# Scan decay from running sums fetched as rows, and four narrow products turned round

## Chip, cores and metric

The kernel runs on one core of one Trainium2 chip. The metric is the device time of one execution in microseconds. All arithmetic is fp32. The engines are named as in the profile: PE is TensorE, DVE is VectorE, ACT is ScalarE, POOL is GpSimd and SP is SyncE, which here only issues DMA transfers; ACT issues some too. `SPq`, `ACTq` and the like are the sequencers of these engines, where a DMA's issue is recorded.

## What is computed

A decoder trunk of two layers over 512 tokens of width 1024. Layer 0 mixes with a chunked state-space scan (8 groups of 4 heads, 4 chunks of 128 tokens), layer 1 with sparse attention whose keys an indexer picks; each is followed by a mixture of experts with a router. The part of the scan that the change is about:

```python
A_cs = jnp.cumsum(A, axis=-1)                        # running sums inside a chunk of 128
tril = jnp.tril(jnp.ones((q, q), dtype=bool))
seg = A_cs[..., :, None] - A_cs[..., None, :]        # 128 x 128 differences per head
decay_in = jnp.exp(jnp.where(tril, seg, -jnp.inf))
cb = jnp.einsum('bclgn,bcsgn->bcgls', Cc, Bc)
y_diag = jnp.einsum('bcgjls,bcsgjp->bclgjp', cb[:, :, :, None] * decay_in, Xc)
```

The narrow products are those of the normed tokens `h` (512 x 1024) with few columns:

```python
dt = proj[..., SSD_D_INNER + SSD_CONV_DIM:]          # 32 columns of w_in
g_prob = jax.nn.softmax((t @ w_group + b_group), axis=-1)     # router: 4 columns
e_logits = (t @ w_expert + b_expert)                          # and 16, in both layers
wi = proj[..., DSA_KI_END:]                          # indexer weights, 8 columns
```

## The kernel before

Tokens lie as four tiles of 128 or, transposed as `hT`, as eight blocks of 128 channels by 512 tokens. Each engine has its own instruction list written out by hand, in one order, and waits on semaphores; nothing reorders it. Nearly every PE product goes through one helper at L622, so products are told apart by shape and place.

**Layer 0.** After the norm PE does the dt product (64 records: for each of four token tiles eight matmuls with `hT` as weights and 32 moving columns, two records each), then the projections of group 0, and DVE forms dt, the decay exponents `aa` and their running sums `acs`. The scan then runs over 8 groups of 4 steps (j = 0 to 3, one chunk each). Group g's step on PE is: three transposes (L702), the product of C and B (L706), the **df** matmul (L714), the projection of the next group's x, B and C (L622, eight matmuls 512 wide), the turning of the last step's output (L743), the product with the carried state (L724), four small output matmuls (L727, which wait for DVE's L1548), the state matmul (L735, which waits for POOL's xd), and the projection of z for the next group (L622, 256 wide). At a group's end PE computes a column product with modulation weights (L627).

**Decay before.** POOL multiplies a triangle of ones by `aa` (`triangle`, L524, 128x512). PE multiplies the mask `after` by it into bank 4 (df, L714): that gives the differences of running sums, zero above the diagonal. ACT takes the exponential (L1192) from the bank, and DVE multiplies it by C times B (L1548). POOL's step then does xd (L544), the skip and gate products (L548, L550) and the norm factor (L552, L554).

**SP's queue.** In the scan SP issues, for group g, the weights of group g + 2 (L354, 3 MB in four loads, after PE's last z product of group g), and after PE's column product the modulation weights (L349, 4 MB). After group 0's it also issues four copies of `x` into `slot_rows` in DRAM (L401, 7.5 MB). Ahead of the last group's it issues two slices of the output weights (L376, 2 MB) and two experts (L382 and L386, 6 MB), which wait for the last z product.

**The other narrow products.** Each router (20 columns) and the indexer's wi (8 columns) have the same form as dt: 64 records through L622. Behind each router stands DVE's choice of experts and all of the expert work; behind wi the indexer. The router's weights and biases are loaded by four DMAs that ACT issues (L1229 to L1232) ahead of the norm.

Of the kernel before, what the change touches and what calls it, by code (L numbers as in the profile page):

```python
# [18 lines left out]
F32 = mybir.dt.float32  # L19
I32 = mybir.dt.int32  # L20
ALU = mybir.AluOpType
# [3 lines left out]
P = 128  # L25
# [10 lines left out]
G = 8  # L36
# [38 lines left out]
    "xn_stored": 16, "rt_in": 64, "pe_rt": 1, "d_g": 1, "d_e": 1, "a_r": 2, "d_m": 1, "pe_rank": 1, "d_r": 1,  # L75
# [16 lines left out]
CREDIT = ("pe_df", "pe_st", "pe_yt", "d_bt", "a_ex", "a_yn", "a_ye", "d_skip", "d_cb", "d_w", "d_y", "d_st", "d_mu",  # L92
# [3 lines left out]
def build(nc, t):  # L96
    with ExitStack() as ctx:
# [57 lines left out]
        bank = [ctx.enter_context(nc.psum_tensor(f"bank{i}", [P, 512], F32)) for i in range(8)]  # L155
        xn_dram = [nc.dram_tensor(f"xn_rows{l}", (SEQ, D), F32, kind="Internal").ap() for l in range(2)]
# [8 lines left out]
        after = sb("after", [P, P])  # L165
        before = sb("before", [P, P])
        causal = sb("causal", [P, P])
        ones = sb("ones", [P, P])
        iota = sb("iota", [P, P])
# [53 lines left out]
        tria = [cv(JH, P) for _ in range(2)]  # L223
# [4 lines left out]
        dtb, alog, dsk = cv(HEADS), cv(HEADS), cv(HEADS)  # L228
        prow, brow = th[0][:, 0:P], th[1][:, 0:P]
# [3 lines left out]
        gn_w = [cv(2) for _ in range(2)]  # L233
        yss, yrs = cv(1), cv(1)
# [14 lines left out]
        rtw = mv(KD, NG + NE)  # L249
# [38 lines left out]
        wiw = av(KD, IH)  # L288
# [58 lines left out]
        def _(sp):  # L347
# [104 lines left out]
            sp.dma_start(wiw, dsa_in[:, :, OFF_WI:OFF_WI + IH]).then_inc(sem("wqi_in"), 16)  # L452
# [25 lines left out]
        def _(pool):  # L478
# [8 lines left out]
            mask(after, 1.0, 0.0, ALU.is_gt, 1)  # L487
# [32 lines left out]
            def triangle(g, j, m):  # L520

                if due(m - 1):
                    pool.wait_ge(sem("pe_df"), count("pe_df", m - 1))
                pool.tensor_tensor(tria[j % 2], rep(upto[:], JH), bc(aa[:, j, bass.DynSlice(g * JH, JH)], P),  # L524
                                   ALU.mult).then_inc(sem("p_tri"), 1)
# [4 lines left out]
            triangle(0, 0, 0)  # L530
# [25 lines left out]
            def group(g, par, last):  # L556
                if not last:
# [4 lines left out]
                    params(g + 1, 1 - par)  # L562
                for j in range(NT):
                    step(g, j, par, last)
# [54 lines left out]
        def _(pe):  # L619
# [31 lines left out]

            pe.wait_ge(sem("consts"), 1)
# [37 lines left out]
            def scan_in(g, par, j):  # L690
# [17 lines left out]
                pe.wait_ge(sem("p_tri"), m + 1)  # L708
                if due(m):
                    pe.wait_ge(sem("a_ex"), count("a_ex", m))  # L710
                turned_ys = m if j == 0 else m - 1
                if due(turned_ys):
                    pe.wait_ge(sem("a_ye"), count("a_ye", turned_ys))
                pe.matmul(bank[4][:], after[:], tria[j % 2].rearrange("p h l -> p (h l)"), start=True, stop=True  # L714
                          ).then_inc(sem("pe_df"), 1)
# [39 lines left out]
            project_z(0, 0, 1)  # L755
            for j in range(2, NT):
# [56 lines left out]
            def moe(l):  # L813
# [5 lines left out]
                pe.wait_ge(sem(f"rt_in.{l}"), count(f"rt_in.{l}", 64))  # L819
                for tt in range(NT):  # L820
                    for k in range(KD):
                        last = mm(bank[4][:, tt * 20:(tt + 1) * 20], hT[:, k, tt * P:(tt + 1) * P], rtw[:, k], k, KD)
                last.then_inc(sem(f"pe_rt.{l}"), 1)
# [134 lines left out]

            for j in range(5):
# [6 lines left out]
            for tt in range(NT):  # L966
                for k in range(KD):
                    last = mm(bank[2][:, tt * IH:(tt + 1) * IH], hT[:, k, tt * P:(tt + 1) * P], wiw[:, k], k, KD)
            last.then_inc(sem("pe_wi"), 1)
# [135 lines left out]
        def _(act):  # L1105
# [18 lines left out]

            act.dma_start(ccol[:], t["c"][0].rearrange("(p k) -> p k", k=KD)).then_inc(sem("c_in"), 16)
# [15 lines left out]
            norm(0)  # L1141
            act.wait_ge(sem("d_v"), 1)
# [34 lines left out]
            act.drain().then_inc(sem("a_dec"), 1)  # L1177
            conv_tanh(0, 0)
# [44 lines left out]
            def moe(l):  # L1223
# [6 lines left out]
                act.dma_start(rtw[:, :, NG:], t["moe_w_expert"][l].rearrange("(p k) n -> p k n", k=KD)).then_inc(s, 16)  # L1230
# [5 lines left out]
                norm(i)  # L1236
# [663 lines left out]
```

## Time and profile before

| | us |
|---|---|
| median of three runs (1619.45, 1621.27, 1623.92) | 1621.27 |
| profiled execution | 1625.61 |
| its span in the profile | 1623.4 |
| PE busy in the span | 1324.4 (82%) |
| DVE busy | 662.0 (41%) |
| ACT busy | 317.9 (20%) |
| POOL busy | 210.9 (13%) |

The page sums one execution; the timeline and the chain of waits show single stretches. In a timeline a row joins neighbouring instructions of one engine and kind: start, busy time, engine, line, tiles, and in brackets the idle time before it and what ended that. The scan runs from 137 to about 600 us, its group 1 begins at 197, group 2 at 257 (SP's rows mark them), group 3 at 317 and the last at 557. The stretch shown as a steady group is that from 317 on.

### The profile page before, as it was taken

How to read it: one execution, taken by the hardware profiler on the slowest of the kernel's cores; microseconds unless marked ns; L12 is line 12 of the kernel's file. 1: busy time of each engine (PE TensorE's matmuls, PEld its weight loads, DVE VectorE, ACT ScalarE, POOL GpSimd, SP SyncE). 2: the span in 40 equal slices, each digit the busy share in tenths (PEclk: the TensorE clock that was granted, in tenths of full speed). 3: DMA queues.
4: the chain of work that ended last, by engine and by line, in shares of the span. 5: the costliest groups of instructions: out<-in, count | busy, mean ns of one | idle time of the engine just before them, and what ended most of it. 6: DMA issues, size and time to landing. Idle time of an engine off the chain costs nothing.

```text
span 1623.4 us, 14670 instructions
## 1 busy us (share of the span) xinstructions
PE 1324.4 (82%) x4858; PEld 744.2 (46%) x4858; DVE 662.0 (41%) x1327; ACT 317.9 (20%) x768; POOL 210.9 (13%) x299
## 2 busy tenths in 40 slices
PE   0589999999999969986697992997879996497792
PEld 0555666666666644445332341453344445233340
DVE  1534665675675644023221224056824322322123
ACT  1012222222223210010111111111135531011110
POOL 1001332332233330000100002001010000000002
PEclk9989999999999959995798996978879997698896
DMA  9502195135232265316499927200062007399944
GB/s 346 180 1 78 45 331 181 57 124 181 81 100 104 107 261 203 154 53 261 155 390 426 425 93 235 104 1 1 0 152 108 1 1 291 136 389 426 423 175 183
DMA packets 95752, 282.50 MB, mean 174 GB/s; under 512 B 16272, under 2 KB 49216, under 8 KB 79424
## 3 DMA queue, kind: packets, MB, share of 16 engines
q1 hardware_dynamic: 76160, 241.22, 39.5%
q0 software_dynamic: 6048, 22.02, 3.7%
q10 hardware_dynamic: 13472, 18.35, 3.1%
q8 instruction: 38, 0.62, 0.2%
q14 instruction: 34, 0.28, 0.0%
HBM read 261.65 MB, written 27.79 MB: 178 GB/s over the span
## 4 chain that ended last, share of the span: by engine, by line
PE 57%; issue 21%; DVE 6%; DMA 6%; POOL 3%; ACT 2%; DVEq 2%; SPq 1%; POOLq 1%; ACTq 1%
PE bank L622 46%; DMA wts<-in_moe_w 4%; PE bank L627 2%; PE bank L714 1%; SPq L382 1%; PE bank L727 1%; DVE work L1404 1%; PE bank L844 1%; PE bank L1029 1%; POOL work L612 1%; POOL work L601 1%; ACT xn L1355 1%; PE bank L1042 1%; PE bank L637 1%; ACTq L1231 1%
## 5 line engine op out<-in xcount | busy, mean ns | idle before, releaser
L622 PE MATMUL bank<-wts 128*128 128x512 f32 (+1 forms) x1280 | 467.0, 521 | 6.4 <-DVE work L1404 5.5
L622 PE MATMUL bank<-wts,work 128*64 128x512 f32 (+1 forms) x1120 | 383.4, 618 | 35.9 <-DMA wts<-in_moe_w 15.9
L622 PEld LDWEIGHTS bank<-wts 128*128 128x128 f32 x1280 | 250.0, 196 | 215.7 <-issue 195.4
L622 PEld LDWEIGHTS bank<-wts,work 128*64 128x64 f32 (+1 forms) x1120 | 148.9, 169 | 251.6 <-issue 237.9
L1404 DVE SCALAR_TENSOR_TENSOR work<-work,bank 128x256 f32<-128x256 f32 x58 | 24.4, 420 | 227.8 <-ACT work L1258 217.4
L622 PE MATMUL bank<-work 128*64 128x512 f32 (+2 forms) x304 | 102.8, 594 | 17.3 <-DVEq L1684 15.6
L1108 ACT ACTIVATE work<-bank 128x512 f32<-128x512 f32 (+1 forms) x115 | 60.1, 539 | 268.1 <-PE bank L622 234.4
L1404 DVE SCALAR_TENSOR_TENSOR work<-work 128x512 f32<-128x512 f32 (+5 forms) x129 | 100.4, 779 | 26.8 <-ACT work L1155 13.1
L1404 DVE SCALAR_TENSOR_TENSOR wts<-wts,cond 128x1024 f32<-128x1024 f32 x75 | 96.8, 1290 | 4.7
L582 POOL DMA_INDIRECT work<-xn_rows,work x26 | 24.8, 956 | 381.4 <-PE bank L844 275.1
L622 PE MATMUL bank<-xn,work 128*64 128x512 f32 (+1 forms) x96 | 51.0, 693 | 21.0 <-DMA work<-in_moe_w 14.7
L637 PE MATMUL bank<-ident,xn 128*128 128x128 f32 x128 | 27.7, 377 | 45.5 <-DVE xn L1429 37.0
L1258 ACT ACTIVATE work<-bank 128x256 f32<-128x256 f32 x26 | 10.0, 384 | 270.4 <-PE bank L622 270.4
L622 PEld LDWEIGHTS bank<-work 128*64 128x64 f32 (+1 forms) x304 | 38.0, 172 | 49.2 <-issue 30.2
L1249 ACT ACTIVATE work<-bank,modcol,acol 128x128 f32<-128x128 f32 x104 | 39.2, 457 | 69.5 <-PE bank L844 57.0
L548 POOL TENSOR_TENSOR work<-work 128x256 f32<-128x256 f32 x32 | 28.2, 882 | 188.9 <-DVE work L1558 124.5
L1115 ACT ACTIVATE xn<-x_res 128x1024 f32<-128x1024 f32 x16 | 16.8, 1051 | 166.3 <-DVE x_res L1603 119.1
L622 PE MATMUL bank<-work,wts 128*128 128x20 f32 (+2 forms) x256 | 45.4, 338 | 2.8 <-DVE wts L1437 1.8
L622 PEld LDWEIGHTS bank<-work,wts 128*128 128x128 f32 x256 | 45.2, 280 | 3.8 <-DVE wts L1437 3.3
L1729 DVE TENSOR_TENSOR work<-bank,work 128x512 f32<-128x512 f32 x26 | 18.0, 692 | 68.6 <-PE bank L622 68.6
L637 PEld LDWEIGHTS bank<-ident,xn 128*128 128x128 f32 x128 | 21.4, 209 | 52.0 <-DVE xn L1429 37.6
L1834 DVE CUSTOM_DVE_ANT_0 xn<-bank,work 128x128 f32<-128x128 f32 (+3 forms) x64 | 27.6, 488 | 42.2 <-PE bank L1029 42.1
(191 smaller groups left out, 1408.0 us busy)
## 6 DMA issues: line engine op xcount, KB each, us to landing
wts<-in_moe_w SPq DMA_DIRECT2D x90, 1024.0 KB, 20.9
wts<-in_ada_w SPq DMA_DIRECT2D x10, 4096.0 KB, 13.7
work<-in_moe_w SPq DMA_DIRECT2D x24, 1024.0 KB, 21.5
wts<-in_ssd_w_in SPq DMA_DIRECT2D x16, 1024.0 KB, 9.7
slot_rows<-work ACTq DMA_DIRECT2D x26, 512.0 KB, 7.8
xn<-in_moe_w SPq DMA_DIRECT2D x12, 1024.0 KB, 21.8
wts<-in_ssd_w_in SPq DMA_DIRECT2D x16, 512.0 KB, 13.3
wts<-in_ssd_w_out SPq DMA_DIRECT2D x8, 1024.0 KB, 5.0
```

The lines of the kernel that those rows point to most:

```text
L382: sp.dma_start(w13[s][:, i], src).then_inc(sem(f"exp13_{s}.{l}"), 16)
L548: pool.tensor_tensor(yb, yb, skip, ALU.add)
L582: pool.indirect_dma_start(xg[b % 2], None, xn_dram[l], bass.IndirectOffsetOnAxis(ap=idx[:, b:b + 1], axis=0)).then_inc(sem(f"gath{l}_{b % ...
L622: return pe.matmul(out, lhsT, rhs, start=(k == 0), stop=(k == n - 1))
L627: last = pe.matmul(bank[7][:, GC + at + k:GC + at + k + 1], rows[:, k:D:KD], ones[:, 0:1], start=True, stop=True)
L637: last = pe.transpose(bank[k % 2][:, tt * P:(tt + 1) * P], xn[:, tt, k:D:KD], ident[:])
L1108: return act.activation(out, in_, ACT.Copy)
L1115: act.activation(xn[:, tt], x[:, tt], ACT.Square, accum_out=ssq[:, i, tt:tt + 1]).then_inc(sem(f"n_sq.{i}"), 1)
L1249: act.activation(xgT[par][:, 4 + k, :], bank[1][:, k * P:(k + 1) * P], ACT.Identity, bias=modcol[:, 3 * i, 4 + k:5 + k], scale=acol[:, i, ...
L1404: return dve.scalar_tensor_tensor(out=out, in0=a, scalar=s, in1=b, op0=op0, op1=op1)
L1729: dve.tensor_tensor(yo[par][:, 0:512], bank[6][:], gatebc[:, 0:512], ALU.mult)
L1834: dve.tensor_tensor_reduce(out=Sm[u % 2][:, i, 0:w], in0=bank[i][:, 0:w], in1=sel[:, tt, 0:w], scale=HD ** -0.5, scalar=-3e38, op0=ALU.add ...
```

## The change

It does two things. First, the differences of running sums no longer come from PE. PE transposes `acs` once, ACT copies it and stores it to DRAM (`decay_rows`). For each group and step SP loads the 4 x 128 sums of the group's heads as one row of 2 KB into all 128 partitions (`load_sums`, 256 KB in SBUF, into one of two tiles `seg`), after the exponential of two steps before. POOL subtracts each partition's own sum, and takes the minimum with zero (`differences`, two instructions of 128x512). ACT's exponential reads that tile. `triangle`, `after` and df are gone. Entries on the other side of the diagonal become exp(0) and are masked by C times B, as before. Second, a narrow product has the weights (32 columns) as the stationary operand and all 512 tokens moving: eight matmuls on four strips of 32 columns in turn; ACT copies the 128 x 512 partial sums, and four matmuls with a matrix `fold` of stacked identities add the four strips and turn the result. The router's weights are padded to 32 columns by one more DMA; wi takes the 32 columns that end with its own 8.

```diff
+            def load_sums(g, j):
+                m = g * NT + j
+                if m > 1:
+                    sp.wait_ge(sem("a_ex"), count("a_ex", m - 1))
+                sp.dma_start(seg[j % 2].rearrange("p h l -> p (h l)"),
+                             row_bc(acs_dram[j, g * JH:(g + 1) * JH, :].rearrange("h l -> (h l)"), JH * P)).then_inc(sem(f"sums_in{j % 2}"), 16)
+            sp.wait_ge(sem("sums_stored"), 16)
+            load_sums(0, 0)
+            load_sums(0, 1)
             def ssd_loads(g, par, last):
                 if not last:
                     sp.wait_ge(sem("pe_z"), g * NT + NT)
                     load_group(g + 2, par)
+                for j in range(NT):
+                    if j < 2 or g < G - 1:
+                        load_sums(g + j // 2 if j >= 2 else g, (j + 2) % NT)
                 sp.wait_ge(sem("pe_ad"), g + 1)
                 load_ada(g + 3, ada[0], sem("ada_in"))
...
-                pool.tensor_tensor(tria[j % 2], rep(upto[:], JH), bc(aa[:, j, bass.DynSlice(g * JH, JH)], P),
-                                   ALU.mult).then_inc(sem("p_tri"), 1)
+            def group_sums(gn, par):
+                pool.tensor_copy(gacs[par], acs[:, :, bass.DynSlice(gn * JH, JH)])
+                pool.drain()
+            def differences(g, j, par):
+                pool.wait_ge(sem(f"sums_in{j % 2}"), g * 32 + 16 * (j // 2) + 16)
+                at = bc(gacs[par][:, j], P)
+                pool.tensor_tensor(seg[j % 2], seg[j % 2], at, ALU.subtract)
+                pool.drain()
+                pool.tensor_scalar(seg[j % 2], seg[j % 2], 0.0, None, ALU.min).then_inc(sem("p_seg"), 1)
...
                 if not (last and j == NT - 1):
                     if j < NT - 1:
-                        triangle(g, j + 1, m + 1)
+                        differences(g, j + 1, par)
                     else:
-                        triangle(g + 1, 0, m + 1)
+                        differences(g + 1, 0, 1 - par)
...
-                pe.wait_ge(sem("p_tri"), m + 1)
-                pe.matmul(bank[4][:], after[:], tria[j % 2].rearrange("p h l -> p (h l)"), start=True, stop=True
-                          ).then_inc(sem("pe_df"), 1)
...
-                pe.wait_ge(sem("a_ex"), count("a_ex", m + (2 if j < NT - 1 else 1)))
+                if due(m):
+                    pe.wait_ge(sem("a_ye"), count("a_ye", m))
...
+            pe.wait_ge(sem("d_cs"), 1)
+            pe.transpose(bank[4][:, 2 * P:3 * P], acs.rearrange("p c h -> p (c h)"), ident[:]).then_inc(sem("pe_cs"), 1)
...
+            act.wait_ge(sem("pe_cs"), 2)
+            copy(acsT, bank[4][:, 2 * P:3 * P])
+            act.drain()
+            act.dma_start(acs_dram.rearrange("c h l -> (c h) l"), acsT).then_inc(sem("sums_stored"), 16)
...
-                    act.wait_ge(sem("pe_df"), count("pe_df", m + 1))
+                    act.wait_ge(sem("p_seg"), m + 1)
-                    act.activation(decay.rearrange("p h l -> p (h l)"), bank[4][:], ACT.Exp).then_inc(sem("a_ex"), 1)
+                    act.activation(decay, seg[j % 2], ACT.Exp).then_inc(sem("a_ex"), 1)
...
+            def narrow(parts_bank, w):
+                for k in range(KD):
+                    cols = slice(32 * (k % 4), 32 * (k % 4) + 32)
+                    last = pe.matmul(parts_bank[cols, :], w[:, k, :], hT[:, k, :], start=(k < 4), stop=(k >= 4))
+                last.then_inc(sem("pe_parts"), 1)
+            def narrow_sum(n, out, parts, cols):
+                pe.wait_ge(sem("a_parts"), n)
+                width = cols.stop - cols.start
+                for tt in range(NT):
+                    last = pe.matmul(out[:, tt * width:(tt + 1) * width], parts[:, tt * P:(tt + 1) * P], fold[:, cols],
+                                     start=True, stop=True)
+                return last
...
-            for tt in range(NT):
-                for k in range(KD):
-                    last = mm(bank[3][:, tt * HEADS:(tt + 1) * HEADS], hT[:, k, tt * P:(tt + 1) * P], dtw[:, k], k, KD)
-            last.then_inc(sem("pe_dt"), 1)
+            narrow(bank[5], dtw)
+            narrow_sum(1, bank[3], dt_parts, slice(0, HEADS)).then_inc(sem("pe_dt"), 1)
...
+                narrow(bank[6], rtw)
+                narrow_sum(2 + 2 * l, bank[4], rt_parts, slice(0, NG + NE)).then_inc(sem(f"pe_rt.{l}"), 1)
...
+            narrow(bank[3], wiw)
             for j in range(5):
...
+                if j == 1:
+                    narrow_sum(3, bank[2], wi_parts, slice(32 - IH, 32)).then_inc(sem("pe_wi"), 1)
...
+            def parts_out(n, parts, parts_bank):
+                act.wait_ge(sem("pe_parts"), n)
+                copy(parts, parts_bank[:]).then_inc(sem("a_parts"), 1)
...
+                act.dma_start(rtw[:, :, NG + NE:], t["moe_w_expert"][l].rearrange("(p k) n -> p k n", k=KD)[:, :, 0:32 - NG - NE]).then_inc(s, 16)
```

SP's queue of DMA issues around group 1. Before, from the modulation weights and the `slot_rows` copy of group 0 through the weights that group 1 asks for to the next modulation weights:

```order
L349 DMA wts<-in_ada_w 128x8x1024
L401 DMA slot_rows<-in_x 32x16384 x3
L401 DMA slot_rows<-in_x 32x12288
L354 DMA wts<-in_ssd_w_in 128x8x256
L354 DMA wts<-in_ssd_w_in 128x8x128 x2
L354 DMA wts<-in_ssd_w_in 128x8x256
L349 DMA wts<-in_ada_w 128x8x1024
```

And the same place now (`work<-decay_rows` are the sums):

```order
L355 DMA wts<-in_ada_w 128x8x1024
L422 DMA slot_rows<-in_x 32x16384 x3
L422 DMA slot_rows<-in_x 32x12288
L360 DMA wts<-in_ssd_w_in 128x8x256
L360 DMA wts<-in_ssd_w_in 128x8x128 x2
L360 DMA wts<-in_ssd_w_in 128x8x256
L378 DMA work<-decay_rows 128x512 x4
L355 DMA wts<-in_ada_w 128x8x1024
```

The four loads of sums (for steps 2 and 3 of the group and 0 and 1 of the next) stand behind all of these weights.

SP's queue at the last group, before (output weights L376, experts L382 and L386):

```order
L376 DMA wts<-in_ssd_w_out 128x2x1024 x2
L382 DMA wts<-in_moe_w 128x2048 x2
L386 DMA wts<-in_moe_w 128x2048
L382 DMA wts<-in_moe_w 128x2048 x2
L386 DMA wts<-in_moe_w 128x2048
L349 DMA wts<-in_ada_w 128x8x1024
```

And now:

```order
L355 DMA wts<-in_ada_w 128x8x1024
L397 DMA wts<-in_ssd_w_out 128x2x1024 x2
L403 DMA wts<-in_moe_w 128x2048 x2
L407 DMA wts<-in_moe_w 128x2048
L403 DMA wts<-in_moe_w 128x2048 x2
L407 DMA wts<-in_moe_w 128x2048
L378 DMA work<-decay_rows 128x512 x2
```

The last two loads of sums, for its steps 2 and 3, come behind the output weights and both experts.

POOL's step inside a group, before: triangle for the next step, xd (L544), skip and gate products, norm factor.

```order
L524 TENSOR_TENSOR work<-upto,work 128x512
L543 REGISTER_ALU
L544 ISA
L544 TENSOR_TENSOR work<-work 128x256
L546 REGISTER_ALU
L548 TENSOR_TENSOR work<-work 128x256
L550 TENSOR_TENSOR work<-work 128x256
```

And now, with L549 the subtraction, L551 the minimum and L571 xd:

```order
L547 REGISTER_ALU
L549 TENSOR_TENSOR work<-work 128x512
L551 TENSOR_SCALAR work<-work 128x512
L570 REGISTER_ALU
L571 ISA
L571 TENSOR_TENSOR work<-work 128x256
L573 REGISTER_ALU
L575 TENSOR_TENSOR work<-work 128x256
L577 TENSOR_TENSOR work<-work 128x256
```

One multiplication of 128x512 has become two operations, ahead of xd as the triangle was, and the first of them waits for a load.

## Rows read from the trace of the kernel before

**Rows 1.** Page, part 4: the chain that ended last, by engine and by line.

```profile
PE 57%; issue 21%; DVE 6%; DMA 6%; POOL 3%; ACT 2%; DVEq 2%; SPq 1%; POOLq 1%; ACTq 1%
PE bank L622 46%; DMA wts<-in_moe_w 4%; PE bank L627 2%; PE bank L714 1%; SPq L382 1%; PE bank L727 1%; DVE work L1404 1%; PE bank L844 1%; PE bank L1029 1%; POOL work L612 1%; POOL work L601 1%; ACT xn L1355 1%; PE bank L1042 1%; PE bank L637 1%; ACTq L1231 1%
```

**Rows 2.** Windows, the scan: from:to, length, busy of each engine, PEclk, DMA share, GB/s.

```profile
120.00:600.00 480.00, 460.76 (x1719) 302.21 (x1717) 295.07 (x471) 129.47 (x307) 141.08 (x204) 0.94 0.39 135
```

**Rows 3.** Timeline of PE, narrow products: start, us, operation (dt, router, wi, router).

```profile
70.92 11.89 PE L622 MATMUL bank<-work,wts 128*128 128x32 f32 x64 [0.96 <-ACT wts L1122]
...
749.24 11.02 PE L622 MATMUL bank<-work,wts 128*128 128x20 f32 x64 [0.92 <-DVE wts L1437]
...
1052.01 9.94 PE L622 MATMUL bank<-work,wts 128*128 128x8 f32 x64
...
1365.33 12.56 PE L622 MATMUL bank<-work,wts 128*128 128x20 f32 x64 [0.92 <-DVE wts L1437]
```

**Rows 4.** Timeline: a half-width product of 16 matmuls, and ACT's copy of 128x512.

```profile
801.52 7.09 PE L622 MATMUL bank<-wts,work 128*64 128x512 f32 x32 [1.67 <-DVEq L1712]
...
341.02 0.60 ACT L1108 ACTIVATE work<-bank 128x512 f32<-128x512 f32 x1 [6.27 <-PE bank L622]
```

**Rows 5.** Chain of waits, group 1: start, us, what (L714 is df).

```profile
198.43 1.71 PE bank L714 x2
200.13 8.24 PE bank L622 x16
...
213.70 0.86 PE bank L714 x2
214.56 6.87 PE bank L622 x16
...
235.19 0.70 DVE work L1548
```

**Rows 6.** Windows behind dt and behind wi; the granted clock is third from the end.

```profile
84.00:88.00 4.00, 4.00 (x7) 1.58 (x6) 3.12 (x10) 0.43 (x2) 0.00 (x0) 0.66 0.01 2
...
1068.00:1072.00 4.00, 4.00 (x8) 1.55 (x6) 2.89 (x9) 0.66 (x2) 0.00 (x0) 0.50 0.01 2
```

**Rows 7.** Timeline, ACT's queue ahead of the second router: issue of a bias load.

```profile
1345.69 12.13 ACTq L1231 DMA_DIRECT2D work<-in_moe_b_group  x1
```

**Rows 8.** Timeline, one steady group from 333 to 348 us.

```profile
333.68 0.83 DVE L1404 SCALAR_TENSOR_TENSOR xn<-work 128x512 f32<-128x512 f32 x1
...
338.78 0.61 POOL L544 TENSOR_TENSOR work<-work 128x256 f32<-128x256 f32 x1 [4.82 <-DVE work L1536]
...
342.31 0.65 PE L735 MATMUL bank<-work 128*128 128x256 f32 x2
...
347.46 1.04 POOL L524 TENSOR_TENSOR work<-upto,work 128x512 f32<-128x512 f32 x1
...
347.77 1.27 DVE L1404 SCALAR_TENSOR_TENSOR xn<-work 128x512 f32<-128x512 f32 x1 [0.37 <-ACT work L1161]
```

**Rows 9.** Windows where the scan's weights have drained; the last two numbers are DMA.

```profile
242.00:244.00 2.00, 2.00 (x6) 0.92 (x5) 1.67 (x2) 1.18 (x3) 1.05 (x2) 1.00 0.13 44
...
339.00:340.00 1.00, 1.00 (x4) 0.41 (x3) 0.91 (x3) 0.00 (x0) 0.39 (x1) 1.00 0.05 16
...
588.00:590.00 2.00, 2.00 (x8) 1.71 (x9) 1.62 (x5) 0.00 (x0) 0.77 (x1) 0.50 0.04 16
```

**Rows 10.** Timeline of SP: issues of weight loads (start, us of issue).

```profile
199.84 37.35 SPq L354 DMA_DIRECT2D wts<-in_ssd_w_in  x4
...
317.68 15.38 SPq L354 DMA_DIRECT2D wts<-in_ssd_w_in  x4
...
567.05 1.24 SPq L386 DMA_DIRECT2D wts<-in_moe_w  x1
```

**Rows 11.** Timeline: PE's state matmul of group 1, DVE's state update of the last.

```profile
222.75 0.65 PE L735 MATMUL bank<-work 128*128 128x256 f32 x2
...
578.86 0.42 DVE L1567 TENSOR_TENSOR work<-work,bank 128x256 f32<-128x256 f32 x1
```

More of the change, by code:

```diff
@@ L74 @@
     "pe_gate": 2, "d_gate": 2, "x_up": NT,
[L75 removed]
+    "xn_stored": 16, "rt_in": 80, "pe_rt": 1, "d_g": 1, "d_e": 1, "a_r": 2, "d_m": 1, "pe_rank": 1, "d_r": 1,
     "pe_idx": 1, "d_idx": 1, "over_ids": 1,
@@ L90 @@
 }
-CREDIT = ("pe_df", "pe_st", "pe_yt", "d_bt", "a_ex", "a_yn", "a_ye", "d_skip", "d_cb", "d_w", "d_y", "d_st", "d_mu",
+CREDIT = ("pe_st", "pe_yt", "d_bt", "a_ex", "a_yn", "a_ye", "d_skip", "d_cb", "d_w", "d_y", "d_st", "d_mu",
           "d_ad", "p_y")
@@ L155, in build @@
         bank = [ctx.enter_context(nc.psum_tensor(f"bank{i}", [P, 512], F32)) for i in range(8)]
+        acs_dram = nc.dram_tensor("decay_rows", (NT, HEADS, P), F32, kind="Internal").ap()
         xn_dram = [nc.dram_tensor(f"xn_rows{l}", (SEQ, D), F32, kind="Internal").ap() for l in range(2)]
@@ L164, in build @@
         upto = sb("upto", [P, P])
-        after = sb("after", [P, P])
         before = sb("before", [P, P])
@@ L168, in build @@
         ones = sb("ones", [P, P])
+        fold = sb("fold", [P, 32])
         iota = sb("iota", [P, P])
@@ L222, in build @@
         btok, cbm = cv(P), cv(P)
-        tria = [cv(JH, P) for _ in range(2)]
+        seg = [cv(JH, P) for _ in range(2)]
         dtw = xd.rearrange("p (k h) -> p k h", h=HEADS)
@@ L228, in build @@
         dtb, alog, dsk = cv(HEADS), cv(HEADS), cv(HEADS)
+        dt_parts = cacc[1]
         prow, brow = th[0][:, 0:P], th[1][:, 0:P]
@@ L233, in build @@
         gn_w = [cv(2) for _ in range(2)]
+        gacs = [cv(NT, JH) for _ in range(2)]
+        acsT = xd[:, 0:P]
         yss, yrs = cv(1), cv(1)
@@ L248, in build @@
         gatebc = mv(D)
-        rtw = mv(KD, NG + NE)
+        rtw = mv(KD, 32)
+        rt_parts = yo[0][:, 0:SEQ]
         rtb = mv(NG + NE)
@@ L287, in build @@
         rel = [oT[1][:, 4 * i:4 * i + 4, :].rearrange("p a b -> p (a b)") for i in range(2)]
-        wiw = av(KD, IH)
+        wiw = av(KD, 32)
+        wi_parts = qkn[:, 0:SEQ]
         wi = av(NT, IH)
@@ L486, in _ @@
             mask(upto, 1.0, 0.0, ALU.is_ge, -1)
-            mask(after, 1.0, 0.0, ALU.is_gt, 1)
             mask(before, 1.0, 0.0, ALU.is_gt, -1)
@@ L529, in _ @@
             pool.wait_ge(sem("d_dt"), 1)
-            triangle(0, 0, 0)
+            group_sums(0, 0)
+            differences(0, 0, 0)
             def step(g, j, par, last):
@@ L562, in group @@
                     params(g + 1, 1 - par)
+                    group_sums(g + 1, 1 - par)
                 for j in range(NT):
@@ L817, in moe @@
                 hT_ready(i)
[L819 to L823, printed above, removed]
+                pe.wait_ge(sem(f"rt_in.{l}"), count(f"rt_in.{l}", 80))
+                narrow(bank[6], rtw)
+                narrow_sum(2 + 2 * l, bank[4], rt_parts, slice(0, NG + NE)).then_inc(sem(f"pe_rt.{l}"), 1)
                 pe.wait_ge(sem(f"d_m.{l}"), count(f"d_m.{l}", 1))
@@ L965, in _ @@
                 last.then_inc(sem("pe_qi"), 1)
[L966 to L969, printed above, removed]
+                if j == 1:
+                    narrow_sum(3, bank[2], wi_parts, slice(32 - IH, 32)).then_inc(sem("pe_wi"), 1)
             pe.wait_ge(sem("a_qi"), 5)
@@ L1141, in _ @@
             norm(0)
+            parts_out(1, dt_parts, bank[5])
             act.wait_ge(sem("d_v"), 1)
@@ L1236, in moe @@
                 norm(i)
+                parts_out(2 + 2 * l, rt_parts, bank[6])
                 act.wait_ge(sem(f"d_g.{l}"), count(f"d_g.{l}", 1))
@@ L1308, in _ @@
             norm(2)
+            parts_out(3, wi_parts, bank[3])
             for j in range(5):
@@ L1457, in first_pieces @@
                     ada_out(n).then_inc(sem("d_ada"), 1)
+            dve.wait_ge(sem("consts"), 1)
+            red(fold[:], ident[:].rearrange("p (g e) -> p e g", e=32), ALU.add)
             dve.wait_ge(sem("a_c"), 1)
@@ L1622, in moe @@
                 dve.wait_ge(sem(f"pe_rt.{l}"), count(f"pe_rt.{l}", 1))
-                dve.wait_ge(sem(f"rt_in.{l}"), count(f"rt_in.{l}", 64))
+                dve.wait_ge(sem(f"rt_in.{l}"), count(f"rt_in.{l}", 80))
                 tt_(lg, bank[4][:, 0:80].rearrange("p (t e) -> p t e", e=20), rep(rtb, NT), ALU.add)
```

12 lines of the change are left out of this document (2 added, 10 removed).

## The prediction

> **What bounds the kernel now.** I read the chain that ended last first: 57% of the span is TensorE (PE), 46% the one helper line L622 through which nearly all products go [rows 1]. So what PE no longer has to do counts in full where the chain runs through PE, and nothing elsewhere. The table by stage shows where that is: from 120 to 600 us, the scan, PE is busy 460.76 of 480 us [rows 2]. One df matmul or one stall there is worth what it lasts. The other place is the four narrow products: 64 small matmuls in a row, each row of the timeline 9.94 to 12.56 us long, with everything behind them waiting [rows 3].
>
> I work against the profiled execution (1625.6 us with its 1623.4 us span). It lies 4.3 us above the median of 1621.3, so differences are added to the median.
>
> **Narrow products turned round.** Removed: 11.89 us (dt), 11.02 and 12.56 (the two routers), 9.94 (wi) [rows 3]. Added for each: eight 512-wide matmuls with 32 weight columns on four column strips in turn, one ScalarE (ACT) copy, four small matmuls with the fold matrix. No row has four strips at once. The nearest above is the half-width product: 16 matmuls of 64 columns, two side by side, in 7.09 us [rows 4], so 0.44 each and 3.5 for eight. If four strips gain in proportion to two, it is 6.87 us for eight full-width ones [rows 5] over four, 1.7 to 1.8. I take 2.3, nearer to the proportional end, since the half-width row already gains its whole factor of two. The hop is 0.6 us for a 128x512 copy [rows 4], with 0.3 us for the two hand-overs (my estimate): 0.9. The fold is 8 records (two to a matmul) of the kind of which the router's 64 take 11.0 us, partly at half clock [rows 3]: 0.17 each there, 1.4 for eight at most; at full clock I take 1.0. Sum 4.2.
>
> The Trainium skill, "TensorEngine Tiling (Array Packing)", section Theoretical Speedup, gives up to 4x for a dimension of at most 32. No run here shows it; by it the eight matmuls would be at the lower end and the four products together some 2.4 us cheaper than I put them (an estimate).
>
> Gains. dt: 11.9 - 4.2 = 7.7. After dt the granted clock is 0.66 between 84 and 88 us while wide products already run [rows 6]: half rate from their start at 82.6 (70.92 + 11.89, less the overlap) to about 86.7, 2.1 us lost. The fall came within dt's 12 us; with 4 us in its place I take it to be gone (bound: 0). Router of layer 0: 11.0 - 4.2 = 6.8. wi: its eight matmuls stand ahead of the wide query loop and its copy is hidden under that loop's first two products; only 2.3 and 0.8 of fold count: 9.9 - 3.1 = 6.8. Router of layer 1: 12.6 - 4.2, less what the padding costs. The padding is one more DMA of 1024 small pieces on ACT's queue, behind L1231, whose issue alone took 12.13 us on the path to the norm [rows 7]; I take 1.5 (bounds 0.5 and 3): 6.9. The loads behind the routers are issued when PE has used the weights before, so what follows moves along. Sum of gains: 9.8 + 6.8 + 6.8 + 6.9 = **30.3 us**.
>
> **The scan without df.** 32 matmuls go. At full clock one is 0.86 us, at the start of a group, where the clock is half, 1.71 [rows 5]. For j = 1 and j = 3 the 0.86 counts in full, as PE is what runs. For j = 0 I take 1.1, since part of the half-clock time is taken by the next matmuls instead. Between j = 1 and j = 2 the chain runs over VectorE (DVE): it ends with the decay product, L1548, at 235.19 us [rows 5], behind which PE's L727 comes. There df is hidden and the gain is nothing. Here the change even costs: GpSimd (POOL) had one 128x512 operation per step and gets two, and it disturbs DVE: the same DVE operation is 0.83 us alone and 1.27 beside POOL's L524 [rows 8]. I charge the second operation 0.6 us (0.44 from that row, a little more for the other DVE work; bounds 0 and 1). A group whose sums come in time gains 1.1 + 0.86 - 0.6 + 0.86 = 2.2.
>
> By the Trainium skill, "SBUF - State Buffer", section Who interferes with whom, DVE and GpSimd share a port pair under an exclusive lock, whichever came first holding it. The 1.27 against 0.83 agrees, and the rule speaks against this change: an operation moves from PE, which needs no such port, to POOL.
>
> **When the sums arrive.** This decides it. In each step POOL now first does the differences for the next step, which wait for the 256 KB of sums, and then xd, for which PE's L735 waits; behind L735 stands all of PE. The sums are issued by SyncE (SP) on the queue that carries the weights, and the sums for steps 2 and 3 of a group come after that group's weights (the order excerpts of SP). They can't land before the weights ahead have drained. From the DMA share of the windows, that is 242.3 us in group 1 (0.13 of 242 to 244), 339.05 in the steady group (0.05 of 339 to 340), 588.1 in the last (0.04 of 588 to 590) [rows 9]. The issue rows fit: in group 1 SP needed 37.35 us to issue four weight loads behind the 7.5 MB slot_rows copy, against 15.38 in the steady one, and in the last group the experts' last load is issued at 567.05 [rows 10]. To the drain I add 1.5 us: 0.8 for 256 KB at 338 GB/s (44 at a share of 0.13, the first of [rows 9]), the rest for the landing (estimate). Then POOL needs 1.04 for the subtraction (as L524), 0.14 for the drain, 0.65 for the minimum (bounds 0.61 and 1.04, POOL's 256- and 512-column rows), 0.61 for xd [rows 8]: 2.5 with a hand-over.
>
> - Group 1: PE's L735 of step 1 runs at 222.75 now [rows 11]. After: 242.3 + 1.5 + 2.5 + 0.1 = 246.4, so +23.7. PE then starts again at half clock, as at a group's start, where eight wide matmuls took 8.24 instead of 6.87 [rows 5]; with the small ones 2.4. Steps 2 and 3: +0.6 - 0.86. Sum **+25.8**.
> - Groups 2 to 5: L735 at 339.05 + 4.0 = 343.05 against 342.31 [rows 8], +0.7; this has used up the gains of j = 0 and 1. Steps 2 and 3: -0.3. **+0.5 each, +2.0** (bounds -1.3 and +1.5 each).
> - Groups 0 and 6: nothing large ahead of the sums. **-2.2 each, -4.4.**
> - Last group: the sums for step 2 stand behind 2 MB of output weights, 6 MB of experts and 4 MB of modulation weights. L735 of step 1 ends by 588.1 + 1.5 + 2.5 + 0.1 = 592.2, DVE's state update L1567 1.0 later, 593.2, against 578.86 [rows 11]: **+14.3**.
> - Transpose, copy and store of the sums in the prologue: PE gets one transpose and a wait that VectorE has met by then; +0.5.
>
> Scan: 25.8 + 2.0 - 4.4 + 14.3 + 0.5 = **+38.2 us**. Net 38.2 - 30.3 = +7.9, on the median **1629 us**.
>
> **Rivals.**
> (A) The covers hold: strips run four at once (1.8 for eight, -2.0 in all), the clock no longer falls in wi, so that the projections behind it, at 0.50 from 1068 to 1072 us [rows 6], win 2.0, and POOL's second operation costs DVE nothing (-3.6 over six groups). 7.9 - 7.6 = 0.3: 1622 us. For it: the half-width row gains its full factor. Against it: the 1.27 us row.
> (B) The sums come in time everywhere, because their packets are not held behind the weights. Then no stall remains, seven groups gain 2.2, and the total is -30.3 - 15.4 + 0.5 = -45: 1576 us. For it: 256 KB is little. Against it: SP's issues wait in order, and 37.35 us of issue [rows 10] say that the queue was full. It decides from the point where the sums of group 1 land before about 220 us, 2.5 ahead of L735.
> (C) Slower still: strips overlap only in pairs (+4.8), the minimum takes POOL 1.04 us (+0.4 in six groups, 2.4), and PE's waits in groups 2 to 5 drop the clock, eight matmuls losing 1.4 each time (5.6). Sum +12.8: 1642 us. For it: [rows 5] show half clock after a group's own pause. Against it: in groups 2 to 5 the wait is the 0.7 us by which xd is late and what df leaves free, under 3 us in all.
> That df was not on PE's path at all (the change doesn't shorten the scan anywhere) costs the main case 4 to 5 us more and lies inside its range.
>
> **How the numbers follow.** About 0.3% of the time, 4.9 us, is what a measurement of this kernel can tell from no change: faster is under 1616.4, slower over 1626.1. The main case has 0.53 and reaches from 1618 to 1637, since the stalls are read from drained queues to about 3 us and the strips from bounds 1.2 us apart, four times. A has 0.17, C 0.14, B or a half of it (one of the two stalls absent, 1604 to 1614) 0.16. The range 1604 to 1642 leaves out B whole and the end of C. Faster: 0.16 from B, 0.06 from A's better end. Same: 0.11 of A, 0.17 of the main case. Slower: 0.36 of the main case and C, 0.50.
>
> **What the profile after would show.** The narrow products as eight-matmul rows of about 2.3 us; granted clock 1.00 at 84 to 88 us; no df; in groups 1 and 7 a wait of 20 and more, and some 14 us, of PE for POOL's xd, and of POOL for the sums' DMA; in groups 2 to 5 one short wait. If there is no wait of POOL for that DMA, the forecast is wrong on its main term, and B is right; if the eight matmuls take 3.5 us or more, the gains are short by some 5 us.

## The result, and the profile after

The changed kernel takes 1631.3 us (median of five runs, 1629.6 to 1635.7) against 1623.8 us for the kernel before in the same comparison. The ratio is 1.0058, with a 95% interval of 1.0037 to 1.0079: slower by about half a per cent. The forecast was 1629 us on a median of 1621.3, a ratio of 1.0049, and slower. The profiled run is the longest of the five (1635.7 us), so its 1633.9 us of span stand some 4 us above the typical one.

The first line of the page and the chain by engine, which answer to [rows 1]:

```profile
PE 1269.1 (78%) x4635; PEld 698.5 (43%) x4635; DVE 665.1 (41%) x1328; ACT 320.2 (20%) x773; POOL 265.1 (16%) x337
PE 47%; issue 27%; DVE 6%; DMA 6%; POOL 5%; POOLq 3%; ACT 2%; DVEq 2%; SPq 1%; ACTq 1%
```

PE works 55 us less than before (1324.4), and yet the kernel is slower. PE's share of the chain fell from 57% to 47%, POOL and its sequencer went from 4% to 8%, and "issue" from 21% to 27%. The scan's window shows where PE stands still (compare [rows 2], where PE was busy 460.76 us):

```profile
120.00:600.00 480.00, 414.68 (x1571) 279.17 (x1570) 281.86 (x445) 122.55 (x291) 176.40 (x224) 0.91 0.43 146
```

The lists of waits of PE and of POOL from 100 to 640 us (line and what it waited for: us in all, times, longest) name it (here and below `...` marks lines left out):

```profile
PE bank L769 <- POOL work L571: 58.4, 6, 26.8
...
POOL work L549 <- DMA work<-decay_rows: 106.6, 7, 31.9
```

L769 is the state matmul (L735 before), L571 is xd, L549 the subtraction. POOL waits for the sums seven times: 14.3 us for the first load, ahead of the scan's first matmul, and six times inside the scan, 92.4 us, each time with PE behind it. SP's timeline has the reason: each group's sums (L378) are issued when the four weight loads (L360) have been.

```profile
181.90 0.55 SPq L355 DMA_DIRECT2D wts<-in_ada_w  x1
...
185.10 37.07 SPq L360 DMA_DIRECT2D wts<-in_ssd_w_in  x4
222.22 33.04 SPq L378 DMA_DIRECT2D work<-decay_rows  x4
268.61 0.55 SPq L355 DMA_DIRECT2D wts<-in_ada_w  x1
...
330.38 0.55 SPq L355 DMA_DIRECT2D wts<-in_ada_w  x1
...
572.18 0.56 SPq L355 DMA_DIRECT2D wts<-in_ada_w  x1
...
584.17 2.33 SPq L378 DMA_DIRECT2D work<-decay_rows  x2
632.23 0.56 SPq L355 DMA_DIRECT2D wts<-in_ada_w  x1
```

The load of modulation weights (L355) is a group's mark: it is issued when PE has ended the group before. The same marks before:

```profile
196.65 0.54 SPq L349 DMA_DIRECT2D wts<-in_ada_w  x1
...
257.77 0.54 SPq L349 DMA_DIRECT2D wts<-in_ada_w  x1
...
317.10 0.54 SPq L349 DMA_DIRECT2D wts<-in_ada_w  x1
...
555.73 0.54 SPq L349 DMA_DIRECT2D wts<-in_ada_w  x1
...
601.08 0.55 SPq L349 DMA_DIRECT2D wts<-in_ada_w  x1
```

From mark to mark group 1 now takes 268.61 - 181.90 = 86.7 us, group 2 takes 61.8 and the last group 60.1. Before, these were 61.1, 59.3 and 45.4; the issues behind them are those of [rows 10].

In the steady group, which begins at 330.38, the timeline shows the chain of one late row of sums:

```profile
353.78 1.04 POOL L549 TENSOR_TENSOR work<-work 128x512 f32<-128x512 f32 x1 [8.66 <-DMA work<-decay_rows]
...
354.98 1.54 POOL L551 TENSOR_SCALAR work<-work 128x512 f32<-128x512 f32 x1 [0.16 <-issue]
356.49 0.61 POOL L571 TENSOR_TENSOR work<-work 128x256 f32<-128x256 f32 x1
...
357.34 0.67 PE L769 MATMUL bank<-work 128*128 128x256 f32 x2 [3.58 <-POOL work L571]
357.85 5.30 PE L650 MATMUL bank<-wts 128*128 128x256 f32 x16
```

The sums are there 23.4 us after the mark, POOL needs 3.3 us to the end of xd, and PE has waited 3.58 us. The z product behind it takes 5.30 us instead of the 3.62 of other steps: the granted clock is 0.51 from 358 to 360 us, 0.64 to 362, and 1.00 again from there, so a part of it runs at half rate.

The narrow products, which answer to [rows 3] and [rows 6]: the eight turned matmuls of dt, the four fold matmuls, and the clock behind dt and behind wi.

```profile
71.60 1.92 PE L684 MATMUL bank<-wts,work 128*32 128x512 f32 x16 [0.96 <-ACT wts L1155]
74.23 1.08 PE L692 MATMUL bank<-fold,work 128*128 128x32 f32 x8 [0.71 <-ACT work L1141]
...
84.00:88.00 4.00, 4.00 (x10) 1.71 (x10) 0.74 (x3) 0.00 (x0) 0.00 (x0) 1.00 0.00 0
...
1060.00:1064.00 4.00, 4.00 (x11) 1.78 (x10) 0.00 (x0) 0.00 (x0) 0.00 (x0) 1.00 0.00 0
```

dt takes 3.7 us from its first matmul to the end of the fold, where it took 11.89, and the granted clock stays at 1.00 behind it and behind wi (whose eight matmuls start at 1041.34 here).

Over the whole kernel, in us from the two profiles:

| stretch | before | after | change | forecast |
|---|---|---|---|---|
| to the first scan matmul | 137.3 | 126.3 | -11.0 | -9.3 |
| groups 0 and 6 | 118.6 | 112.2 | -6.4 | -4.4 |
| group 1 | 61.1 | 86.7 | +25.6 | +25.8 |
| groups 2 to 5 | 238.7 | 246.9 | +8.3 | +2.0 |
| last group | 45.4 | 60.1 | +14.7 | +14.3 |
| from there to the end | 1022.3 | 1001.7 | -20.6 | -20.5 |
| span | 1623.4 | 1633.9 | +10.5 | +7.9 |

### The profile page after: what moved, and what is told of

Read it like the earlier page. It is cut to its first block, busy times and chain, and to the rows that moved or that the text cites. A ratio compares the mean times of both kernels' runs of the same rounds, so it can differ in the third digit from the quotient of the medians.

```text
span 1633.9 us, 14320 instructions
## 1 busy us (share of the span) xinstructions
PE 1269.1 (78%) x4635; PEld 698.5 (43%) x4635; DVE 665.1 (41%) x1328; ACT 320.2 (20%) x773; POOL 265.1 (16%) x337
## 4 chain that ended last, share of the span: by engine, by line
PE 47%; issue 27%; DVE 6%; DMA 6%; POOL 5%; POOLq 3%; ACT 2%; DVEq 2%; SPq 1%; ACTq 1%
PE bank L650 38%; DMA wts<-in_moe_w 4%; PE bank L655 2%; POOLq L576 1%; SPq L403 1%; POOLq L550 1%; PE bank L878 1%; ACT xn L1401 1%; DVE work L1450 1%; POOL work L577 1%; PE bank L1062 1%; POOL work L629 1%; PE bank L665 1%; POOL work L640 1%; DVE wts L1450 1%
## 5 line engine op out<-in xcount | busy, mean ns | idle before, releaser
L650 PE MATMUL bank<-wts 128*128 128x512 f32 (+1 forms) x1280 | 474.0, 528 | 4.7 <-DVE work L1450 4.7
L769 PE MATMUL bank<-work 128*128 128x256 f32 x48 | 18.0, 460 | 58.4 <-POOL work L571 58.4
L549 POOL TENSOR_TENSOR work<-work 128x512 f32<-128x512 f32 x32 | 36.0, 1125 | 107.9 <-DMA work<-decay_rows 106.6
L551 POOL TENSOR_SCALAR work<-work 128x512 f32<-128x512 f32 x32 | 52.6, 1644 | 5.1 <-issue 5.1
```

What stands on the lines that cost most here:

```text
L549: pool.tensor_tensor(seg[j % 2], seg[j % 2], at, ALU.subtract)
L551: pool.tensor_scalar(seg[j % 2], seg[j % 2], 0.0, None, ALU.min).then_inc(sem("p_seg"), 1)
L650: return pe.matmul(out, lhsT, rhs, start=(k == 0), stop=(k == n - 1))
L769: pe.matmul(bank[7][:, 0:GC], btok, xd, start=True, stop=True).then_inc(sem("pe_st"), 1)
```

## The experiments

**One half at a time.** The first two runs split the change; their edits are given in words. The narrow products alone:

```diff
-            narrow products as 64 records of hT as weights
+            narrow(...), parts_out(...), narrow_sum(...)
             triangle, after, df as before
```

> The kernel before with the four narrow products turned round and the decay still by triangle and df. Theory (the narrow products gain on PE's path, the decay part loses): between the two profiles the scan starts 11.0 us earlier and the stretch behind it is 20.6 us shorter, so 31.6 us less than before: ratio 0.9805, about 1591 us. Rival (part of the shorter tail belongs to the decay part, for example through DMA traffic): only dt and the products' own durations, under 25 us, ratio above 0.985.

Measured: 1590.8 us, ratio 0.9791 (0.9762 to 0.9819). And the decay alone:

```diff
             narrow products as before
-            triangle(g, j, m); df matmul
+            load_sums(g, j); group_sums, differences
```

> The kernel before with the running sums fetched as rows and the narrow products as they were. Theory: the groups change as between the two profiles (-3.7, +25.6, +2.4, +1.6, +2.4, +1.8, -3.2, +15.3), 42 us more than before: ratio 1.026, about 1664 us; group 1 lasts some 87 us and group 7 some 60. Rival (the losses come from the narrow part's use of the clock or of ACT): below 1.015.

Measured: 1665.9 us, ratio 1.0268 (1.0232 to 1.0304). On PE's list of waits the same line stands as in the changed kernel, which had 58.4:

```profile
PE bank L751 <- POOL work L567: 59.5, 6, 26.9
```

Both theories hold. By the ratios, on a median of 1622.0, -33.9 and +43.5 us make +9.6, and the whole change +9.4. The intervals of the halves are some 5 us to either side, so within that the halves add up.

**What the sums of group 1 wait for.** Here only the place of the 7.5 MB copy is changed.

```diff
-                if g == 0:
+                if g == G - 1:
                     for n in range(0, OVER * P, SEQ):
                         sp.dma_start(y_dram[...], ...)
```

> The changed kernel with the 7.5 MB copy into slot_rows issued behind the last group's sums instead of after group 0, nothing else moved. Theory (sums wait behind what SP issued before): group 1 falls from 86.7 us to the 62 of groups 2 to 5, group 7 stays at 60, total 24 us less, about 1607 us, ratio 0.990. Rival (the sums are late because of the weights' wait on PE or of seg coming free, not of the bytes ahead): group 1 stays above 80 us.

Measured: 1618.1 us, ratio 0.9972 (0.9949 to 0.9994). SP's marks, and a new wait of PE:

```profile
181.26 0.55 SPq L355 DMA_DIRECT2D wts<-in_ada_w  x1
244.42 0.55 SPq L355 DMA_DIRECT2D wts<-in_ada_w  x1
...
PE bank L650 <- DMA wts<-in_ssd_w_out: 6.9, 1, 6.9
```

Group 1 falls to 63.2 us, near its neighbours' 61.5 to 63.6, so what its stall had beyond theirs was the copy's, as the theory said. The total did not follow all the way (13 us instead of 24). 6.9 us of the rest are this wait: in its new place the copy holds up the output weights after the scan. The remaining 4 us are not explained. The last group stays at 61.2.

**Another queue.** ACT issues the load itself behind the exponential that frees the tile (the new lines are shortened).

```diff
-                for j in range(NT):
-                    if j < 2 or g < G - 1:
-                        load_sums(g + j // 2 if j >= 2 else g, (j + 2) % NT)
...
                     act.activation(decay, seg[j % 2], ACT.Exp).then_inc(sem("a_ex"), 1)
+                    if j < 2 or not last:
+                        act.wait_ge(sem("a_ex"), count("a_ex", m + 1))
+                        act.dma_start(seg[j % 2]..., sums of step j + 2).then_inc(sem(f"sums_in{j % 2}"), 16)
```

> The changed kernel with the sums loaded by ACT's own queue, right behind the exponential that frees the tile, instead of SP's. Theory (queue order alone makes them late): no wait of POOL for the sums over 2 us, groups 0 to 6 each 56 to 57 us like groups 0 and 6 of the changed kernel, group 7 about 45: narrow part's -31.6 and seven times -3.3, about 1568 us, ratio 0.966. Rival (the transfers are slow beside 4 and 3 MB of weights whichever queue issues them): waits stay in groups 1 to 5 and 7, and the total lies above 1590. Second rival (POOL's two operations, 2.9 us a step, are a bound of their own): no waits for sums but groups of 59 us and more, about 1588.

Measured: 1578.2 us, ratio 0.9732 (0.9701 to 0.9764). SP's marks, POOL's wait for sums in the whole scan, and the landing of the sums that ACT issued in group 1 (from 182 to 232 us):

```profile
181.51 0.54 SPq L355 DMA_DIRECT2D wts<-in_ada_w  x1
248.25 0.54 SPq L355 DMA_DIRECT2D wts<-in_ada_w  x1
305.62 0.54 SPq L355 DMA_DIRECT2D wts<-in_ada_w  x1
...
POOL work L546 <- DMA work<-decay_rows: 26.4, 3, 13.9
...
DMA to landing us min/median/max: 9.5/11.8/22.9
```

Of the three waits the 13.9 us is that for the first load, ahead of the scan; inside the scan 11.0 us are left in group 1 and 1.5 in the last group. Groups 2 to 6 take 57.0 to 57.6 us and the last 46.8: the place behind the weights on SP's queue is what made them late, and the second rival (59 us and more) falls too. Group 1 is the miss, with 66.7 us. There a row of sums took up to 22.9 us to land although nothing stood ahead of it on ACT's queue.

**The copy's pieces.** The same, with the copy split into two column halves (eight DMAs instead of four), which makes its pieces 2 KB rows instead of long contiguous stretches of DRAM.

```diff
-                        sp.dma_start(y_dram[a:b, :], x[0:rows, :])
+                        for c in range(2):
+                            sp.dma_start(y_dram[a:b, c * 512:(c + 1) * 512], x[0:rows, c * 512:(c + 1) * 512])
```

> The run with the sums on ACT's queue, and the 7.5 MB copy issued as column halves (rows of 2 KB) in place of whole stretches. In the run with ACT's queue alone group 1 still took 66.7 us against 57.5 of its neighbours, and POOL waited 11 us for sums there. Theory (long contiguous pieces of the copy hold up the small rows of another queue): group 1 falls to 58, about 1569 us, ratio 0.967. Rival (14.5 MB share the engines with the sums whatever their pieces): group 1 stays at 65 or more, 1578.

Measured: 1571.1 us, ratio 0.9700 (0.9669 to 0.9730). Marks, and the landings of the same stretch:

```profile
181.45 0.54 SPq L355 DMA_DIRECT2D wts<-in_ada_w  x1
239.60 0.54 SPq L355 DMA_DIRECT2D wts<-in_ada_w  x1
296.58 0.54 SPq L355 DMA_DIRECT2D wts<-in_ada_w  x1
...
DMA to landing us min/median/max: 5.2/9.3/9.6
```

Group 1 falls to 58.2 us, and the sums land in at most 9.6 us. The trace's DMA records have the pieces: in the run before, the copy went in 128 records of 64 and 48 KB, each 1.8 to 4.1 us long (median 2.7); now nearly all of SP's records from 196 to 210 us are 2 KB, median 0.08 us. In those 14 us 49 rows of sums moved before and 128 now, beside 4.90 MB on SP's queue before and 4.20 now. So it was in the main the length of the copy's pieces. The Trainium skill, "DMA: Bandwidth & Descriptors", section Queues, rings and completion order, says that a DMA engine changes between queues only at the end of a packet; 22.9 against 9.6 us agrees with it, though no run here shows whether one record of the trace is one such packet. If the 128 rows of a load are spread evenly over the 16 engines and each row waits for one piece, eight waits of 2.7 us make some 22 us (an estimate from these records). This is the fastest version: some 58 us less than the changed kernel by their ratios (0.9700 and 1.0058) and 15 less than the narrow products alone (0.9791), 20 by the medians.

**POOL's second operation.** With SP's order left as it is, POOL adds a mask tile to the rows and ACT subtracts the own sum as the exponential's bias, so that one 128x512 operation of POOL is left.

```diff
-                pool.tensor_tensor(seg[j % 2], seg[j % 2], at, ALU.subtract)
-                pool.drain()
-                pool.tensor_scalar(seg[j % 2], seg[j % 2], 0.0, None, ALU.min).then_inc(sem("p_seg"), 1)
+                pool.tensor_tensor(seg[j % 2], seg[j % 2], rep(past_neg[:], JH), ALU.add).then_inc(sem("p_seg"), 1)
...
-                    act.activation(decay, seg[j % 2], ACT.Exp).then_inc(sem("a_ex"), 1)
+                    for h in range(JH):
+                        last_h = act.activation(decay[:, h], seg[j % 2][:, h], ACT.Exp, bias=gacs[par][:, j, h:h + 1])
+                    last_h.then_inc(sem("a_ex"), 1)
```

> The changed kernel, SP's order as it is, with one POOL operation a step instead of two: POOL adds a mask tile (0 or a large negative number) to the rows, and ACT's exponential, in four pieces of 128x128, subtracts the partition's own sum as its bias. Theory (POOL's minimum, 1.73 us instead of the 0.65 forecast, stands between the late sums and xd): groups 1 to 5 and 7 each 1.9 us shorter and, where PE's wait drops below about 2 us, 1 more from the clock: 11 to 16 us less than the changed kernel, 1616 to 1620. Rival (POOL is covered): within 4 us of the changed kernel's 1631.

Measured: 1620.1 us, ratio 0.9997 (0.9972 to 1.0022), below the changed kernel by 11 us as medians go and by 10 as ratios go. PE's wait for xd:

```profile
PE bank L770 <- POOL work L572: 50.6, 6, 25.1
```

That is 7.8 us less in six waits, 1.3 each. Two pairs from PE's timeline, the state matmul with its wait and the z product behind it, in groups 3 and 4:

```profile
353.04 0.67 PE L770 MATMUL bank<-work 128*128 128x256 f32 x2 [2.33 <-POOL work L572]
353.55 3.62 PE L651 MATMUL bank<-wts 128*128 128x256 f32 x16
...
411.63 0.67 PE L770 MATMUL bank<-work 128*128 128x256 f32 x2 [2.53 <-POOL work L572]
412.14 5.30 PE L651 MATMUL bank<-wts 128*128 128x256 f32 x16
```

Here the z product took 3.62 us at a granted clock of 1.00 behind the wait of 2.33 us, and 5.30 us at 0.68 behind that of 2.53. Of groups 2 to 5 two have the 3.62 us now, where the changed kernel had 4.77 to 5.30 in all four. The theory holds at its lower end. Then the same on top of the fastest version:

```diff
             sums on ACT's queue, copy in halves
-                subtract and min on POOL, one exponential
+                mask added on POOL, exponential in four pieces with bias
```

> All together: sums on ACT's queue, the copy in halves, one POOL operation a step. Theory: on top of the run with copy in halves POOL's second operation no longer holds up DVE between steps 1 and 2, worth 0.5 to 1 us in seven groups: 1562 to 1566 us, ratio 0.963 to 0.966, better than the narrow products alone (1591) by 25 or more. Rival (nothing of POOL's is on the path once the sums are early): within 2 us of the run with copy in halves.

Measured: 1573.1 us, ratio 0.9707 (0.9669 to 0.9745). Against 0.9700 there is no gain, so the rival holds: when the sums come early POOL's second operation is covered. From group 1's mark to the last group's end it is 391.6 us against 392.5, where the theory had 3.5 to 7 us less. This run can't say what the second operation costs DVE, since ACT does three operations more in it.

**The strips' order.** For the narrow products alone, the eight matmuls in the order of strips 0,0,1,1,2,2,3,3.

```diff
-                    cols = slice(32 * (k % 4), 32 * (k % 4) + 32)
+                    cols = slice(32 * (k // 2), 32 * (k // 2) + 32)
```

> The run with the narrow products alone, with the eight matmuls of a narrow product put on the strips in the order 0,0,1,1,2,2,3,3 instead of 0,1,2,3,0,1,2,3. One look at the length of these rows, 1.92 us for eight now. Theory (neighbours in the order overlap only on different strips): two at a time where the strip changes, 3.5 to 4 us. Rival (a strip's second matmul starts as soon as its own strip is free, and others pass it): near 1.9; full serial would be 6.9.

Measured once, 1592.7 us. The timeline's row for dt:

```profile
71.74 1.95 PE L660 MATMUL bank<-wts,work 128*32 128x512 f32 x16 [0.96 <-ACT wts L1137]
```

1.95 against 1.92 us, and the fold starts 2.67 instead of 2.63 us after the first matmul, so it is no matter of how ends are drawn. My theory fell: neighbours need not be on different strips. In both runs the trace has the 16 records starting in four groups of four, each group within 0.07 us and the groups 0.43 us apart: four run at a time in either order.

**The order on SP's queue alone.** Last, no other queue, only another place.

```diff
+                load_sums(g, 2)
                 if not last:
                     sp.wait_ge(sem("pe_z"), g * NT + NT)
                     load_group(g + 2, par)
-                for j in range(NT):
-                    if j < 2 or g < G - 1:
-                        load_sums(...)
...                  (last group: output weights)
+                load_sums(g, 3)
...                  (last group: experts, in place of the two loads below)
+                load_sums(g + 1, 0)
+                load_sums(g + 1, 1)
```

> The changed kernel with all loads still on SP's queue, in another order: the sums for step 2 of a group ahead of that group's 3 MB of weights, and in the last group the sums for step 2 ahead of the output weights and those for step 3 ahead of the experts. The 7.5 MB copy stays where it was. Theory (order alone): groups 2 to 5 fall from 61.9 to 57.5, the last from 60 to 46, group 1 still waits for the copy (some 67 us instead of 86.7): 17 + 14 + 20 = 51 us less than the changed kernel's 1631, about 1580, ratio 0.974. Rival (the queue of SP as such is slow for these rows, or SP's own waits for PE and ACT hold them): group 7 stays above 52, total above 1595.

Measured: 1590.0 us, ratio 0.9802 (0.9770 to 0.9834). Marks of groups 1 and 2, PE's wait for xd, and the landing of sums in group 1:

```profile
184.76 0.55 SPq L355 DMA_DIRECT2D wts<-in_ada_w  x1
...
262.60 0.55 SPq L355 DMA_DIRECT2D wts<-in_ada_w  x1
...
318.83 0.55 SPq L355 DMA_DIRECT2D wts<-in_ada_w  x1
...
PE bank L773 <- POOL work L575: 18.7, 1, 18.7
...
DMA to landing us min/median/max: 7.0/21.2/35.4
```

Groups 2 to 5 take 56.2 to 58.1 us, the last 45.6: order alone does it, on the same queue. Of PE's six waits one is left, in group 1 (77.8 us, where I had expected 67): its sums still stand behind the copy and took 35.4 us to land. That is the 10 us by which the run missed its expectation.

The group lengths of all runs, in us:

| run | group 1 | groups 2 to 5 | group 6 | last |
|---|---|---|---|---|
| before | 61.1 | 59.3 to 60.0 | 59.3 | 45.4 |
| changed | 86.7 | 61.6 to 61.8 | 56.6 | 60.1 |
| narrow products alone | 60.7 | 59.3 to 60.4 | 59.3 | 45.1 |
| copy issued late | 63.2 | 61.5 to 63.6 | 56.9 | 61.2 |
| sums on ACT's queue | 66.7 | 57.0 to 57.6 | 57.4 | 46.8 |
| and copy in halves | 58.2 | 56.9 to 57.6 | 57.8 | 47.6 |
| SP in another order | 77.8 | 56.2 to 58.1 | 57.1 | 45.6 |

## Why the prediction was right, step by step

- **The stalls.** The forecast that the sums land 1.5 us after the weights ahead have drained came out: 23.4 us after the mark in the steady group, as worked out (339.05 + 1.5, less the mark at 317.1), and +25.6 and +14.7 us in groups 1 and the last against +25.8 and +14.3. The runs show the cause: in group 1 the copy (63.2 us without it), elsewhere the order (57 us with the sums ahead of the weights or on another queue). Rival B, that the packets are not held behind the weights, fell: POOL waited 92.4 us for them inside the scan.
- **The minimum on POOL** was the term I sized worst. I had 0.65 us with bounds of 0.61 and 1.04, from POOL's other operations. Its median is 1.73, as these rows of the changed kernel show (duration in ns, min/median/max):

```profile
L549 POOL TENSOR_TENSOR work<-work x32: 1034/1038/1865, 109.3 to 614.1; 128x512 f32<-128x512 f32 x32
...
L551 POOL TENSOR_SCALAR work<-work x32: 1487/1732/1867, 110.5 to 616.1; 128x512 f32<-128x512 f32 x32
```

  Both bounds came from operations between two tensors; none of those rows was an operation with a constant. In the steady group's row it is 1.54, and the state matmul comes 26.96 us after the mark where I had 25.95 (343.05 less 317.1): 1.0 us too late. The z product behind PE's wait adds 1.7 (5.30 us instead of 3.62). That second piece I had put into rival C and not into the main case, arguing that the wait is under 3 us in all; it became 3.6 to 4.1, and in the run with one operation even one of 2.53 was followed by the loss. Together the two are more than what groups 2 to 5 had too much (+8.3 instead of +2.0, or 2.1 a group, outside my bound of +1.5). The rest of a group was better than I put it: without the z product's loss, the steady group gains 1.85 us behind the state matmul where I had 0.3. In groups 1 to 5 PE does not wait for DVE's decay product at all, while with the sums in time (copy in halves) it does so in every group, mostly for 1.0 us.
- **The scan without df.** Groups 0 and 6 gained 3.7 and 2.7 us, I had 2.2 each. With the sums in time (copy in halves against narrow products alone) it is 1.4 to 3.5 us a group in groups 1 to 6, near the forecast, and the last group loses 2.4: PE waits 12.9 us there for DVE's decay product, 6.1 with the narrow products alone. So df was on the path in part, as put. Of my 0.6 us for POOL's grip on DVE the pages show the kind and not the size: DVE's busy time is 662.0 us with the narrow products alone and 672.2 with the copy in halves, some 0.3 us more in each of the 32 steps. What of that reaches the path stays open: the run that took the second operation away (667.9) changed ACT's work too and gained nothing.
- **The narrow products** gave 33.9 us by themselves (interval 29.4 to 38.6) where I had 30.3, so the sum is not shown to be off. Three of its sizes were. Four strips at once are 1.92 us for eight matmuls, nearer to the proportional bound than my 2.3: the Trainium skill's "TensorEngine Tiling (Array Packing)", section Theoretical Speedup, with its factor of up to 4, is borne out by 6.87 [rows 5] over 1.92, a factor of 3.6. The clock stayed up behind wi too, which I had left to rival A. And the padding of the second router cost twice what I put. ACT's queue ahead of that norm, which answers to [rows 7], and then the last row's counterpart before:

```profile
1360.77 12.37 ACTq L1274 DMA_DIRECT2D work<-in_moe_w_expert  x1
1373.17 2.87 ACTq L1275 DMA_DIRECT2D work<-in_moe_b_group  x1
...
1377.12 0.78 ACT L1155 ACTIVATE wts<-bank,modcol,acol 128x512 f32<-128x512 f32 x1 [16.68 <-issue]
```

```profile
1358.89 0.78 ACT L1122 ACTIVATE wts<-bank,modcol,acol 128x512 f32<-128x512 f32 x1 [13.51 <-issue]
```

  ACT stood idle 16.68 us ahead of its first copy, 13.51 before, and PE waits 10.21 us for that copy, 6.93 before, so the extra DMA costs some 3.2 us, a little above my upper bound of 3. That the errors took each other back is luck: the tail is -20.6 against -20.5.
- **The sum.** The main case was right in its mechanism and in both of its large terms. Its error of 2.6 us between the profiles (+10.5 against +7.9) is a surplus of 6 in groups 2 to 5 against deficits in the prologue and in groups 0 and 6. That the total came so near is in part luck, as those errors have opposite signs.

## What to carry to other kernels

A small load that an engine waits for should not stand on a queue behind large prefetches: here 256 KB behind 7 to 14.5 MB turned a gain into a loss. Another place on the same queue was worth 41 us, another queue 53. When a transfer of long contiguous stretches shares the DMA engines with small urgent rows, try it in short rows: here that took 8.5 us off the one group in which they met. Before moving work from PE to an idle engine, ask which waits the work brings along, and price an operation from a row of the same kind, not from the nearest in size.

## What the runs showed of the hardware that I had not expected

- POOL's minimum with a constant on 128x512 took 1.49 to 1.87 us, median 1.73; its subtraction of two tensors of that size 1.03 to 1.87, median 1.04.
- Eight 32-column matmuls of 512 columns took 1.92 us with the strips in turn and 1.95 with each strip twice in a row.
- A 256 KB load on ACT's queue took up to 22.9 us to land beside a copy in pieces of 48 and 64 KB on SP's queue, at most 9.6 us when the copy went in rows of 2 KB.
- A wait of PE of 3.58 us was followed by a granted clock of 0.51 from 358 to 360 us, and the next product took 5.30 us instead of 3.62.
